# Feed-forward 1 in two phases: gate/up for all chunks first, then the down projection as seven products of block sums

## The diff under test

The first feed-forward is split in two phases. Phase one does only gate and up for all 22 chunks, on all eight PSUM banks (four for even chunks, four for odd ones), and keeps every hidden tile in SBUF; ten of them go to DRAM and come back. Phase two does the down projection: the 22 hidden chunks are split in even and odd ones, the 8 output slices in two groups of four, the tokens in the two tiles, and the product is formed as seven products of block sums (P1 to P7) instead of eight. Each product has 4 output slices d, and each of these 28 units runs over 11 chunk pairs, 3 matmuls each, in one PSUM bank. Banks hold the sums that products share; results leave PSUM as a copy by ScalarE (16 units) or an addition by VectorE (12 units). The hidden block sums are made by GpSimd (T1, T3) and VectorE (T2, T4), the weight sums by GpSimd, and high and low parts by ScalarE and VectorE as before. The bridge is rewritten too: part of its work for the first token tile is issued within the last product, GpSimd adds squares in pairs before the matmul by ones, and the number of ones matmuls goes from 16 to 8. The diff, cut to its core:

```diff
-PROGRAM = ["A12", "A11", "A22", 0, "S1", "S2", 1, "S4", "S3", 2, 3]
...
-LOW_ORDER = ["A11", "A22", "S1", "A12", "S2", "S4", "S3"]
...
+PROGRAM_2 = ["A11", "A12", "S1", "S2", "S4", "S3", "A22"]
+PROGRAM_3 = ["A11", "S1", "S2", "A22", "A12", "S4", "S3"]
...
+CP = HIDDEN // 2
+DPAIRS = KC // 2
+P1, P2, P5, P6, P7, P4, P3 = range(7)
+DOWN_UNITS = 7 * DPAIRS
+THIRDS = [slice(0, 4), slice(4, 8), slice(8, CP)]
+DOWN_OPS = 12
+WD_EARLY, WD_LATE = 7, 6
+WD_SWITCH = 3 * (5 * DPAIRS + 1)
+WD_ADDED = [u for u in range(DOWN_UNITS) if u // DPAIRS in (P5, P6, P7, P3)]
+
...
-    wd1 = dram_in("wd1", [HIDDEN, P, D_MODEL])
+    wd1 = dram_in("wd1", [2, KC, P, CP * P])
+    spill = nc.dram_tensor("spill", [len(SPILLED), P, TT], F32).ap()
...
+        def down_block(product, p):
+
+            return h_block({P1: "B11", P2: "B21", P5: "B11", P6: "B11", P7: "B12", P4: "B21", P3: "B22"}[product], p)
...
+        def down_bank(product, d):
+
+            return ps[:, d + (4 if product in (P2, P5, P3) else 0), :]
...
+            def spill_out(c):
+                sp.wait_ge(h_done, NT * c + 2)
+                sp.dma_start(spill[SPILLED.index(c), :, :], hidden(c, 1)).then_inc(spilled, 16)
+
+            def load_back(k):
+                sp.dma_start(h_block("B12", k), spill[k, :, :]).then_inc(reloaded, 16)
+
...
+                sp.dma_start(flat(stash[d][:]), wd1[0, d + DPAIRS, :, :]).then_inc(stash_in[d], 16)
+
...
-            def down_slice(c, i):
-
-                n, d = down_n(c, i), 4 * (c % 2) + i
-                if i == 0 and c % 2 == 0:
-                    pe.wait_ge(hl_done, NT * c)
-                if i % 2 == 0:
-                    pe.wait_ge(wd_ready, quarter_n(c, i // 2))
-                if n > 2:
-                    pe.wait_ge(y_done, n - 2)
-                for j in range(2):
-                    of = 2 * (c // 2 - 1) + j
-                    for t in range(NT):
-                        last = split3(pe, bank_pairs[d % 2][:, t, :], wdh[:, i // 2, j, i % 2, :], wdl[:, i // 2, j, i % 2, :],
-                                      h_hi(of, t), h_lo(of, t), start=j == 0, stop=j == 1)
-                last.then_inc(d1_full, 1)
...
+            def down_unit(u):
+
+                product, d = divmod(u, DPAIRS)
+                if product == P1:
+                    pe.wait_ge(copied, copy_n(HIDDEN - 2, "u0"))
+                    pe.wait_ge(combined, combined_n(HIDDEN - 2, 2))
+                elif product == P2:
+                    pe.wait_ge(copied, copy_n(HIDDEN - 1, "u0"))
+                    pe.wait_ge(combined, combined_n(HIDDEN - 1, 2))
+                elif product == P5:
+                    pe.wait_ge(y_dve, dve_out_n(P2, d))
+                elif product == P4:
+                    pe.wait_ge(y_dve, dve_out_n(P7, d))
+                else:
+                    pe.wait_ge(y_act, act_out_n({P6: P1, P7: P6, P3: P5}[product], d))
+                for p in range(CP):
+                    m = 3 * u + p // 4
+                    if p % 4 == 0:
+                        pe.wait_ge(wd_ready, m + 1)
+                    if d == 0:
+                        pe.wait_ge(down_ready, op_n(product, p))
+                    hi, lo = down_op(CP * product + p)
+                    last = split3(pe, down_bank(product, d), wd_third(wd_hi_at, m)[:, p % 4, :], wd_third(wd_lo_at, m)[:, p % 4, :],
+                                  hi, lo, start=p == 0 and product in (P1, P2, P5), stop=p == CP - 1)
+                    if p % 4 == 3 or p == CP - 1:
+                        last.then_inc(wd_used, 1)
+                    if (u, p) == (DPAIRS * P3, 7):
+                        out_square_sums(0)
...
             chunk_0()
             chunk_1()
             for c in range(FIRST, HIDDEN):
-                for item in program(c):
-                    if item in OPS:
-                        product(c, item)
-                    else:
-                        down_slice(c, item)
-            last_out()
+                for op in program(c):
+                    product(c, op)
+            for unit in range(DOWN_UNITS):
+                down_unit(unit)
             first_values(0)
             project(UPFRONT[0])
...
+            def weight_high(m):
+
+                if m // 3 in WD_ADDED:
+                    act.wait_ge(wd_added, wd_added_n(m))
+                else:
+                    act.wait_ge(wd_in[m % WD_EARLY], wd_landed(m))
+                act.activation(wd_third(wd_hi_at, m), wd_fp32(m), ACT.Copy).then_inc(wd_hi, 1)
+
+            def block_high(product, p):
+
+                n = CP * product + p
+                if n >= DOWN_OPS:
+                    before = (n - DOWN_OPS) // CP
+                    act.wait_ge(wd_used, 3 * (DPAIRS * before + DPAIRS - 1) + (n - DOWN_OPS) % CP // 4 + 1)
+                elif n < 8:
+                    act.wait_ge(product_done, product_n(HIDDEN - 1, "A22" if n < 4 else "S2"))
+                else:
+                    act.wait_ge(product_done, PRODUCTS)
+                if product in (P1, P2, P3):
+                    act.wait_ge(h_done, NT * (2 * p + (product != P1)) + (2 if product == P3 else 1))
+                else:
+                    act.wait_ge(t13_added if product in (P5, P7) else t24_added, p + 1 + (CP if product in (P7, P4) else 0))
+                act.activation(down_op(n)[0], down_block(product, p), ACT.Copy).then_inc(down_hi, 1)
...
+            def weight_low(m):
+
+                dve.wait_ge(wd_hi, m + 1)
+                dve.tensor_tensor(wd_third(wd_lo_at, m), wd_fp32(m), wd_third(wd_hi_at, m).bitcast(F32), ALU.subtract).then_inc(wd_ready, 1)
+
+            def block_low(product, p):
+
+                n = CP * product + p
+                hi, lo = down_op(n)
+                dve.wait_ge(down_hi, n + 1)
+                dve.tensor_tensor(lo, down_block(product, p), hi.bitcast(F32), ALU.subtract).then_inc(down_ready, 1)
+
+            def down_out(u):
+
+                product, d = divmod(u, DPAIRS)
+                if product in (P2, P7, P3):
+                    dve.wait_ge(wd_used, unit_done(u))
+                    t, k = {P2: (0, d), P7: (1, d + DPAIRS), P3: (1, d)}[product]
+                    dve.wait_ge(y_act, act_out_n({P2: P1, P7: P5, P3: P6}[product], d))
+                    dve.tensor_tensor(y[:, t, k, :], down_bank(product, d), y[:, t, k, :], ALU.add).then_inc(y_dve, 1)
+
+            def t2_add(p):
+
+                dve.wait_ge(down_ready, op_n(P5, p))
+                dve.wait_ge(h_done, NT * (2 * p + 1) + 2)
+                b = h_block("B11", p)
+                dve.tensor_tensor(b, h_block("B22", p), b, ALU.subtract).then_inc(t24_added, 1)
+
+            def t4_add(p):
+
+                dve.wait_ge(down_ready, op_n(P6, p))
+                dve.wait_ge(t24_added, p + 1)
+                b = h_block("B21", p)
+                dve.tensor_tensor(b, b, h_block("B11", p), ALU.subtract).then_inc(t24_added, 1)
...
-            def add_down(c, i):
-
-                n, d = down_n(c, i), 4 * (c % 2) + i
-                bank = bank_pairs[d % 2]
-                dve.wait_ge(d1_full, n)
-                if n > KC:
-                    dve.wait_ge(y_done, n - KC)
-                    dve.tensor_tensor(tiles2(y[:, d, :]), bank, tiles2(y[:, d, :]), ALU.add).then_inc(y_done, 1)
-                else:
-                    dve.tensor_copy(tiles2(y[:, d, :]), bank).then_inc(y_done, 1)
...
+            for unit in range(DOWN_UNITS):
+                product, d = divmod(unit, DPAIRS)
+                if unit:
+                    down_out(unit - 1)
+                if d == 0 and product != P1:
+                    for p in (9, 10):
+                        block_low(product, p)
+                for third in range(3):
+                    if unit + 1 < DOWN_UNITS:
+                        weight_low(3 * (unit + 1) + third)
+                    if d == DPAIRS - 1 and product != P3:
+                        for p in ((0,), range(1, 5), range(5, 9))[third]:
+                            block_low(product + 1, p)
+                if d < 3:
+                    for p in range(THIRDS[d].start, THIRDS[d].stop):
+                        if product == P5:
+                            t2_add(p)
+                        elif product == P7:
+                            t4_add(p)
+                if unit == DPAIRS * P3 + 1:
+                    for k in range(2):
+                        scale(0, k)
...
+            def t1_add(p):
+
+                pool.wait_ge(down_ready, op_n(P1, p))
+                b = h_block("B11", p)
+                pool.tensor_tensor(b, h_block("B12", p), b, ALU.subtract).then_inc(t13_added, 1)
+
+            def t3_add(p):
+
+                pool.wait_ge(h_done, NT * (2 * p + 1) + 2)
+                pool.wait_ge(t13_added, p + 1)
+                b = h_block("B12", p)
+                pool.tensor_tensor(b, h_block("B22", p), b, ALU.subtract).then_inc(t13_added, 1)
+
+            def weight_add(m):
+
+                product, d = divmod(m // 3, DPAIRS)
```

(190 more changed lines are left out.)

734 lines of the change are left out of this document (345 added, 389 removed).

## What the kernel has to compute

```python
D_MODEL, D_FF = 1024, 2816

def rms_norm(x, g):
    return x * lax.rsqrt(jnp.mean(x * x, axis=-1, keepdims=True) + 1e-6) * g

def swiglu(x, w_gate, w_up, w_down):
    return (jax.nn.silu(x @ w_gate) * (x @ w_up)) @ w_down

def encoder_layer(x, ...):
    h = x + 0.5 * rms_norm(swiglu(rms_norm(x, ff1_pre_g), ff1_w_gate, ff1_w_up, ff1_w_down), ff1_post_g)
    mix, rows = token_mixer(rms_norm(h, mix_pre_g), past, w_in, ...)   # q/k/v projections, two attentions, w_out
    h = h + rms_norm(mix, mix_post_g)
    h = h + 0.5 * rms_norm(swiglu(rms_norm(h, ff2_pre_g), ff2_w_gate, ff2_w_up, ff2_w_down), ff2_post_g)
    return rms_norm(h, final_g), rows
```

## The kernel as it stood

| | before |
|---|---|
| device time, median of 3 (lowest to highest) | 1145.49 us (1145.37 to 1145.51) |
| profiled execution: span of the slowest core | 1143.2 us |
| spans of the 8 cores | 1139.7 to 1143.2 us |
| TensorE (PE) busy | 1109.5 us, 97% |
| VectorE (DVE) busy | 654.3 us, 57% |
| ScalarE (ACT) busy | 418.1 us, 37% |
| GpSimd (POOL) busy | 244.2 us, 21% |
| mean granted TensorE clock, dies 0 and 1 | 0.995, 0.994 of full speed |
| DMA moved | 106.53 MB, mean 93 GB/s |

### Its profile

One profiled execution on the slowest core, in us unless ns is written; L12 is line 12 of the kernel. 1 busy time (PEld: TensorE's weight loads), 2 busy tenths in 40 slices (PEclk: granted clock), 3 DMA queues, 4 the chain that ended last, 5 costly groups with the idle time before them and its releaser, 6 DMA issues. The chain is left out here.

```text
span 1143.2 us, 15562 instructions; the slowest of 8 cores (1139.7 to 1143.2 us)
## 1 busy us (share of the span) xinstructions
PE 1109.5 (97%) x6128; PEld 958.3 (84%) x6128; DVE 654.3 (57%) x962; ACT 418.1 (37%) x746; POOL 244.2 (21%) x174
## 2 busy tenths in 40 slices
PE   6999999999999999999999999899999999999996
PEld 5788888888888888888888776798999888989996
DVE  6976666666666666666666489556646344342202
ACT  6953333333333333333333255445544332330001
POOL 0343222233222233222233000201232311000001
PEclk9999999999999999999999999999999999999998
DMA  9602222221221221122111352411310310999930
GB/s 271 174 28 56 56 56 56 52 51 56 56 56 56 56 56 55 47 56 51 48 47 50 73 158 71 118 54 47 99 45 27 109 45 3 299 323 336 302 114 19
DMA packets 48536, 106.53 MB, mean 93 GB/s; under 512 B 5712, under 2 KB 18512, under 8 KB 48336
## 3 DMA queue, kind: packets, MB, share of 16 engines
q1 hardware_dynamic: 48464, 105.54, 31.3%
HBM read 103.39 MB, written 2.13 MB: 92 GB/s over the span
## 5 line engine op out<-in xcount | busy, mean ns | idle before, releaser
L886 PE MATMUL ps<-operands_a,op_hi 128*128 128x512 f32 x352 | 137.9, 392 | 8.0 <-DVE operands_a L1899 8.0
L1870 DVE TENSOR_TENSOR op_lo<-op_sum,op_hi 128x512 fp32r<-128x512 f32 x118 | 91.3, 787 | 94.8 <-POOL op_sum L2492 92.5
L887 PE MATMUL ps<-operands_a,op_hi 128*128 128x512 f32 x352 | 137.5, 391 | 0.0
L888 PE MATMUL ps<-operands_a,op_lo 128*128 128x512 f32 x352 | 137.4, 390 | 0.0
L886 PE MATMUL ps<-hidden_r,wdh 128*128 128x512 f32 x320 | 124.6, 389 | 0.0
L887 PE MATMUL ps<-hidden_r,wdh 128*128 128x512 f32 x320 | 124.5, 389 | 0.0
L888 PE MATMUL ps<-hidden_r,wdl 128*128 128x512 f32 x320 | 124.5, 389 | 0.0
L2498 POOL TENSOR_TENSOR hidden<-hidden,rstd 128x512 f32<-128x512 f32 x44 | 68.1, 1550 | 250.8 <-ACT hidden L1490 250.8
L2017 DVE TENSOR_TENSOR y<-ps,y 128x1024 f32<-128x1024 f32 x72 | 87.7, 1218 | 53.8 <-PE ps L888 53.8
L1445 ACT ACTIVATE hidden<-ps 128x512 f32<-128x512 f32 x80 | 47.9, 599 | 161.1 <-PE ps L888 159.8
L886 PE MATMUL ps<-operands_b,op_hi 128*128 128x512 f32 x240 | 93.4, 389 | 0.0
(11 more groups left out here) (279 smaller groups left out, 2185.7 us busy)
## 6 DMA issues: line engine op xcount, KB each, us to landing
w<-wg SPq DMA_DIRECT2D x22, 512.0 KB, 11.0
w<-wu SPq DMA_DIRECT2D x22, 512.0 KB, 11.5
w<-wd SPq DMA_DIRECT2D x22, 512.0 KB, 5.2
wd_raw<-wd SPq DMA_DIRECT2D x80, 128.0 KB, 2.3
a_raw<-wg SPq DMA_DIRECT2D x22, 256.0 KB, 4.1
a_raw<-wu SPq DMA_DIRECT2D x22, 256.0 KB, 5.1
op_sum<-wg SPq DMA_DIRECT2D x20, 256.0 KB, 4.3
op_sum<-wu SPq DMA_DIRECT2D x20, 256.0 KB, 2.6
```

The source lines that it names most:

```text
L886: pe.matmul(out, wa, xa, start=start, stop=False, skip_group_check=True)
L887: pe.matmul(out, wa, xb, start=False, stop=False, skip_group_check=True)
L888: return pe.matmul(out, wb, xa, start=False, stop=stop, skip_group_check=True)
L1870: dve.tensor_tensor(op_lo[:, op_slot(op), :, :], op_fp32(c, op), op_hi[:, op_slot(op), :, :].bitcast(F32), ALU.subtract).then_inc(op_ready, 1)
```

## Measured

The edit cost 2.0% of the run time.

| | before | after |
|---|---|---|
| device time, median | 1145.51 us | 1169.39 us |
| lowest | 1145.37 us | 1167.20 us |
| profiled execution: its own time | | 1167.20 us |
| span of its slowest core | 1143.2 us | 1165.4 us |
| spans of the 8 cores | 1139.7 to 1143.2 us | 1150.8 to 1165.4 us |

The ratio is 1.0203 (95% interval 1.019 to 1.0215). The work went away as planned: there are 148 fewer matmul instructions (6128 to 5980), 132 of the down projection and 16 for the 8 ones matmuls, which the records hold as two each. The time did not.

The account below looks back on a forecast made before the run. TensorE was taken to bound the kernel where the change acts, so the number of matmuls counts. Sum: 1145.5 - 29.8 (down matmuls) - 6.9 (ones matmuls) - 2.5 (bridge waits) + 6 (supply and start) = 1112 us, range 1104 to 1124 us.

Parts of the forecast that it names:

- 2 us to the start of phase one: Start of phase one: 2 us lost, since chunks 2 and 3 lose the down slices that gave the splits time.
- the operands come in time: Condition where the change acts: the number of matmuls counts as long as TensorE's operands arrive in time; no size given.
- 132 fewer matmuls x 0.226 us = 29.8 us: Down projection: matmuls go from 1056 to 924, one per 0.226 us, which removes 29.8 us.
- 4 us were forecast: Phase two: 4 us lost on the supply of products P5 and P7 and on P3.
- VectorE's operations at 0.68 us each: Phase two: 8.5 VectorE operations per unit take 5.8 us, which fits in TensorE's 7.5 us.
- The 1.45 us beside GpSimd: Some VectorE operations took 1.45 us beside GpSimd's sums before; the main forecast kept 0.68 us, the rival used 1.45.
- The rival of the prediction: Phase two: VectorE paces it at 1.45 us per operation, 60 us above TensorE's need, about 1167 us; slower had chance 0.05.
- 6 us of ones matmuls saved: Bridge: matmuls by ones go from 16 to 8 at 0.86 us each, put at 6.9 us in the prediction.
- 2.5 us of waits: Bridge: a third of TensorE's 8.1 us of waits goes, as the first tile's residual runs under the last product.

## Looking back

### Why the prediction was wrong: right on the work, wrong on the supply of both phases and on the bridge

The forecast was 1112 us (1104 to 1124), with 0.93 for faster. Measured were 1169.39 us, 1.0203 times the kernel before. It missed by 57 us.

- **The main cause: a loop over the in-order queues paces phase one.** Per chunk of gate/up, the load of three weight blocks (5.4 us), four sums and two silu scalings on GpSimd, and VectorE's and ScalarE's steps between them hang on one another in a ring, because the weight sum S3 is issued on GpSimd behind the second scaling and holds the load buffers. TensorE feels it as a late copy of a PSUM bank, which stands in ScalarE's queue behind S3's high part. In the trace of the changed kernel a round takes 19.9 us (20.4 us on average on the slowest core). Before, a chunk had 132 matmuls, 29.8 us, and the ring hid under them; the change took the 48 down matmuls out and left 84, 19.0 us. With S3 alone issued ahead of that scaling, the time fell to 1145.98 us, all eight cores ended phase one at 439 to 442 us in place of 453 to 464 us, and the waits there fell from 17.5 to 2.6 us. The prediction had looked only at the work removed and at each engine's busy share, gave 2 us to the start of phase one and nothing to its steady state. The step that failed is "the operands come in time": the change moved TensorE's time per chunk below a latency, and no engine has to be busy for that (VectorE was at 52%, GpSimd at 42% of 200 us).
- **132 fewer matmuls x 0.226 us = 29.8 us: right.** With GpSimd's hidden block and weight sums left out of phase two, S3 ahead and four loads of kept weights issued later, phase two took 212.9 us, where 924 matmuls and two by ones make 210.5 us, and the kernel took 1121.9 us.
- **Phase two: 4 us were forecast, 24 us were lost.** The forecast counted VectorE's operations at 0.68 us each and found that they fit into TensorE's 7.5 us per unit. The count was nearly right (an output add falls to VectorE in 12 of the 28 units, not in most), the 0.68 us was not. The 1.45 us beside GpSimd had been seen, but was held for an exception. In phase two it is the rule: the means of the weight and block rests were 0.87 to 1.41 us. With S3 ahead and the kept weights loaded later, four block rests took 6.87 us beside GpSimd's hidden block sums T3, and those took 1.71 us each for 1.29. In the changed kernel TensorE waited 12.1 us for block rests and 1.3 us for weight rests, and over 30 us at the start of product P2 its clock was 0.77, by an estimate (0.23 x 30) up to 7 us more. On top of those two changes of order, with T1 and T3 made by VectorE, and T3 later than before, phase two went from 232.9 to 223.4 us and the kernel from 1142.2 to 1133.3 us; how much of that is the engine and how much the later time of T3 was not separated. The other 10 us go when the weight sums go too. Whether those sums slow VectorE too much or come too late is not settled: with the sums cut to 8 columns, so that they came early, and GpSimd kept busy by additions that nobody needs, phase two took 214.9 us, but that idle work slowed VectorE's block rests less (0.94 against 1.72 us at the start of P2).
- **The rival of the prediction** (VectorE paces phase two, 1167 us) has nearly the measured number, and for the wrong reason: it put 60 us into phase two, which lost 24 us.
- **The bridge: 6 us of ones matmuls saved and 2.5 us of waits were forecast, and it got 5.5 us longer**, 66.2 us after 60.7 us. Its length stayed at 65 to 67 us in every run, so neither the loop nor the block sums make it. The step that failed is that the first tile's work would hide under the last product and take 2.5 us of waits away: the waits became 7.2 us longer (13.3 us after, 6.1 us of them before). The mean granted clock was also lower, 0.90 against 0.97, by an estimate (0.10 x 66 - 0.03 x 61) up to 5 us. What follows is read from the trace and not tried: VectorE still has the first token tile's residual to do when the last down unit ends at 699.1 us, and the last output add starts only at 712.98 us, as the last in this queue (timeline of the changed kernel, VectorE: start us, length us, engine, line, operation, and in brackets the idle time before):

```profile
699.75 2.35 DVE L2078 TENSOR_TENSOR wl<-raw,wh 128x1024 fp32r<-128x1024 f32 x2
702.02 0.68 DVE L2034 TENSOR_TENSOR y<-ps,y 128x512 f32<-128x512 f32 x1
...
710.89 0.75 DVE L2072 SCALAR_TENSOR_TENSOR x<-resid,gains_sb,x 128x512 fp32r<-128x512 f32 x1 [0.65 <-ACT squares L1536]
711.84 1.23 DVE L2078 TENSOR_TENSOR wl<-raw,wh 128x1024 fp32r<-128x1024 f32 x1 [0.19 <-ACT wh L1431]
712.98 0.68 DVE L2034 TENSOR_TENSOR y<-ps,y 128x512 f32<-128x512 f32 x1
```

ScalarE, GpSimd and TensorE in the same view:

```profile
711.71 0.61 ACT L1522 ACTIVATE squares<-y 128x512 f32<-128x512 f32 x1
713.70 0.63 ACT L1522 ACTIVATE squares<-y 128x512 f32<-128x512 f32 x1 [1.38 <-DVE y L2034]
712.40 1.79 POOL L2696 TENSOR_TENSOR squares<-squares 128x512 f32<-128x512 f32 x1 [7.47 <-ACT squares L1522]
714.43 3.75 PE L1082 MATMUL ps<-squares,ones 128*128 128x512 f32 x4 [6.22 <-POOL squares L2696]
```

  The ones matmuls start when the last square (of the add at 712.98) and GpSimd's last sum (of the square that ScalarE made at 711.71, behind the first tile's work in its own queue) are both done, and TensorE waits 6.2 us. So moving the first tile's work under the last product did not take it off the path: the queues had no room for it.
- **A cause that fell as a main one:** the 2.9 MB of kept weights loaded ahead of P2's first weights. Spread out, they left the ratio at 1.017 (1.0125 to 1.0214), and on top of S3 ahead they gave about 3 us.

In sum on the slowest core: 22 us in phase one, 24 us in phase two and some 14 us in the bridge (66.2 us against 60.7 - 6.0 - 2.5 us) come on top of 1145.5 - 36.7 - 2.5 us, the time with the work gone and every operand in time: 1166 us, where the profiled execution took 1167.2 us.

### What to carry to other kernels

When a change takes TensorE's work out of a repeated step, write down the longest ring of waits around that step (load, sum, split, activation, buffer free again) in us from the trace, and compare it with the new length of the step; busy shares say nothing about it. In an in-order queue, put the operation that frees a load buffer ahead of one that only feeds a late consumer. And count VectorE's and GpSimd's SBUF operations together, not each by its own time: with 22 sums moved from GpSimd to VectorE, half of them to a later product as well, VectorE's busy time in phase two did not grow (180.2 us for 224 operations, 183.2 us for 204).

### What the runs showed of the hardware

VectorE and GpSimd hinder each other. A VectorE subtraction of 512 fp32 columns with both inputs in SBUF takes 0.68 us alone and 1.72 us beside GpSimd's sums of the same size, which go from 1.29 to 1.71 us. The VectorE add with one input in PSUM stays at 0.68 us throughout phase two, also when it starts within such a sum (at 712.98 us in the changed kernel, the sum lasting from 712.40 to 714.19). Beside GpSimd additions of 256 columns the same subtraction takes 0.94 us, which fits a delay that goes with the length of the GpSimd instruction; these two points do not show more. By the Trainium skill, "SBUF — State Buffer", section "SBUF: two separate sides", the two engines share a pair of ports that is "an exclusive lock, not a bandwidth split", taken for a whole instruction by a VectorE operation with two SBUF inputs or by a GpSimd one. These numbers agree with that in the main, the spared PSUM add included; but two instructions one after the other would take 0.68 + 1.29 = 1.97 us, and where the two engines alternate here a pair takes 1.72 us.

Short waits cost more than their length, through the clock. In the changed kernel, after waits of 2.4 and 2.3 us at 498 and 501 us, the granted clock was 0.50 (the 1.2 GHz level) from 501.5 to 509 us, and matmuls of phase two started 0.43 us apart there; over 30 us at the start of P2 it was 0.77, and 1.00 once the waits were gone. Windows view of the changed kernel (stretch, its length, busy us and instructions of PE, PEld, DVE, ACT and POOL, then granted clock, DMA share and GB/s):

```profile
494.04:501.50 7.46, 2.75 (x12) 1.64 (x10) 6.17 (x5) 6.83 (x14) 7.46 (x6) 0.95 0.38 132
501.50:508.96 7.46, 6.56 (x12) 3.33 (x12) 7.46 (x6) 2.91 (x6) 7.46 (x5) 0.50 0.13 35
```

The kernel as a whole had 0.980 on that die where the one before had 0.994.
